# Latent attention on one Trainium2 core: rounding the next weights behind both copies of a period, with the fifth split one period later

**Trace summary.** One profiled execution on the slowest core, in us unless ns is written; L12 is line 12 of the kernel. 1 busy time (PEld: TensorE's weight loads), 2 busy tenths in 40 slices (PEclk: granted clock), 3 DMA queues, 4 the chain that ended last, 5 costly groups with the idle time before them and its releaser, 6 DMA issues.

```text
span 1739.0 us, 25519 instructions
## 1 busy us (share of the span) xinstructions
PE 1658.9 (95%) x9824; PEld 1330.6 (77%) x9824; DVE 1076.0 (62%) x1680; ACT 717.7 (41%) x1084; POOL 90.7 (5%) x130
## 2 busy tenths in 40 slices
PE   5979999999999999999989999999999999999897
PEld 2768787888888868777668888888887778876686
DVE  8899877666566765565656554455675564566443
ACT  4423434332333334444443332233556674644431
POOL 0063210000000000000000000000000000000000
PEclk9989999999999989999989999999999999999998
DMA  9342662334443444333222222322322211221131
GB/s 350 100 113 75 230 217 97 145 133 152 174 145 127 155 142 163 130 128 103 70 79 80 98 84 101 102 96 78 103 104 74 73 54 62 85 80 38 59 123 49
DMA packets 48821, 198.79 MB, mean 114 GB/s; under 512 B 8112, under 2 KB 13072, under 8 KB 35424
## 3 DMA queue, kind: packets, MB, share of 16 engines
q1 hardware_dynamic: 36064, 154.52, 25.7%
q0 software_dynamic: 12672, 43.10, 7.4%
HBM read 192.71 MB, written 4.23 MB: 113 GB/s over the span
## 4 chain that ended last, share of the span: by engine, by line
PE 81%; DVE 6%; ACT 5%; issue 5%; DMA 2%; POOL 1%; SPq 1%; DVEq 0%; ACTq 0%; POOLq 0%
PE ps L530 24%; PE ps L532 23%; PE ps L531 23%; ACT w_hi L987 2%; PE ps L636 2%; PE ps L649 2%; PE ps L661 2%; DMA ada<-in_ada_k 1%; PE ps L804 1%; DVE w_lo L1467 1%; ACT pw L1098 1%; PE ps L597 1%; POOL Mtz L347 1%; PE ps L780 1%; DVE nt L1625 0%
## 5 line engine op out<-in xcount | busy, mean ns | idle before, releaser
L530 PE MATMUL ps<-xn_hi,w_lo 128*128 128x512 f32 x1248 | 501.9, 402 | 13.0 <-DVE xn_lo L1617 8.7
L532 PE MATMUL ps<-xn_hi,w_hi 128*128 128x512 f32 x1248 | 489.6, 392 | 0.0
L531 PE MATMUL ps<-xn_lo,w_hi 128*128 128x512 f32 x1248 | 489.2, 392 | 0.0
L1467 DVE TENSOR_TENSOR w_lo<-raw,w_hi 128x2048 fp32r<-128x2048 f32 (+4 forms) x146 | 309.5, 2121 | 185.1 <-ACT w_hi L987 184.9
L987 ACT ACTIVATE w_hi<-raw 128x2048 fp32r<-128x2048 f32 (+4 forms) x147 | 260.9, 1775 | 174.9 <-PE ps L532 165.6
L530 PEld LDWEIGHTS ps<-xn_hi,w_lo 128*128 128x128 f32 x1248 | 236.4, 189 | 70.8 <-issue 19.2
L532 PEld LDWEIGHTS ps<-xn_hi,w_hi 128*128 128x128 f32 x1248 | 235.9, 189 | 50.6
L531 PEld LDWEIGHTS ps<-xn_lo,w_hi 128*128 128x128 f32 x1248 | 236.6, 190 | 44.9
L532 PE MATMUL ps<-act_hi,w_hi 128*128 128x512 f32 x352 | 136.9, 389 | 0.0
L530 PE MATMUL ps<-act_hi,w_lo 128*128 128x512 f32 x352 | 136.9, 389 | 0.0
L531 PE MATMUL ps<-act_lo,w_hi 128*128 128x512 f32 x352 | 136.9, 389 | 0.0
(11 more groups left out here) (399 smaller groups left out, 2434.9 us busy)
## 6 DMA issues: line engine op xcount, KB each, us to landing
raw<-in_weights SPq DMA_DIRECT2D x95, 1024.0 KB, 4.9
adaw<-in_ada_w POOLq DMA_DIRECT2D x64, 512.0 KB, 4.7
raw<-in_weights SPq DMA_DIRECT2D x18, 768.0 KB, 4.1
raw<-in_weights SPq DMA_DIRECT2D x16, 640.0 KB, 3.9
ada<-in_ada_k SPq DMA_DIRECT2D x8, 1024.0 KB, 17.9
rot<-in_ada_w POOLq DMA_DIRECT2D x16, 512.0 KB, 4.8
fbias<-f_dram SPq DMA_DIRECT2D x16, 256.0 KB, 4.1
raw<-in_weights SPq DMA_DIRECT2D x8, 512.0 KB, 3.6
```

The costliest lines, as they stand in the source:

```text
L530: pe.matmul(bank, lo_w, hi_x, start=start, stop=False)
L531: pe.matmul(bank, hi_w, lo_x, start=False, stop=False)
L532: return pe.matmul(bank, hi_w, hi_x, start=False, stop=stop)
L1467: V.tensor_tensor(w_lo[:, slot, w], raw[:, slot, w], f32(w_hi[:, slot, w]), ALU.subtract).then_inc(split_lo, 1)
```

**Starting point.**

- median of 3 runs: 1742.33 us (1740.4 to 1746.88)
- the profiled execution's own time: 1740.67 us
- its span, first to last instruction: 1739.0 us
- what lies around the span: 1.67 us
- TensorE busy (PE): 1658.9 us, 95%
- VectorE busy (DVE): 1076.0 us, 62%
- ScalarE busy (ACT): 717.7 us, 41%
- mean granted clock of TensorE: 0.983 of full speed

**Reference program.**

```python
def chunk_causal_softmax_attention(q, k, v):
    ...
        z = jnp.einsum("bhqd,bshd->bhqs", q_blk, k).astype(jnp.float32) * scale
        p = jax.nn.softmax(jnp.where(allowed, z, -jnp.inf), axis=-1)
        return jnp.einsum("bhqs,bshd->bqhd", p.astype(v.dtype), v)
...
        y_sb = jnp.einsum("bsc,cd->bsd", o_sb * jax.nn.silu(gate_sb), w_o_sb[l])
...
        g = jax.nn.sigmoid(gate_logits + b_gate[l]).reshape(b, s, N_BRANCH, D_MODEL)
        merged = g[:, :, 0, :] * y_sb + g[:, :, 1, :] * y_mla
```

**Change tried.** ScalarE does both copies of a period in a row, and the split behind them; before, the split stood between them. The fifth split, of chunk `g1_1`, moves from period 12 to period 13, on ScalarE and on VectorE, since both read the table. VectorE's order within a period is as before, and so is TensorE's program. The merges behind periods 4, 6, 9 and 12 stay where they are.

```diff
-SPLIT_AT = (1, 3, 6, 8, 12)
+SPLIT_AT = (1, 3, 6, 8, 13)
...
             if 1 <= n <= pairs:
                 turned_copy(base + 2 * n - 2)
+                turned_copy(base + 2 * n - 1)
             if later:
                 later()
-            if 1 <= n <= pairs:
-                turned_copy(base + 2 * n - 1)
             if n >= 5 and n % 4 == 1:
                 pair = n // 4 - 1
                 gated_hi("gate_mla", pair, omla[pair // 2][:, pair % 2, 0], sg_mla)
```

**Forecast.** TensorE was taken as the bound, busy 79.46 of the stage's 87.0 us, its waits all for ScalarE's copies. Four later splits and the fifth's net cost sum to 3.86: 1742.33 + 3.8 = 1746.1 us, range 1741 to 1749.5.

**Outcome.** New time over old: 1.003, so close to no change.

The changed kernel takes 1747.73 us (median of 20 runs, 1744.02 to 1751.63) where the kernel before takes 1742.53 (20 runs, 1736.88 to 1746.88). The ratio is 1.003, with a 95% interval of 1.0021 to 1.0039: 5.2 us slower, between 3.7 and 6.8. That is within the 0.5% that I had set as the bound of "no change", but clear of zero, so these runs tell much less than 0.5% apart. The lower end lies so near the 3.8 us of my sum that the runs alone hardly show that anything is missing from it; the profile has to. The profiled execution took 1748.96 us, its span 1747.3 us.

The account below looks back on a forecast made before the run.

Parts of the forecast that it names:

- my sum: Costs in the stage, 0.36 + 0.49 + 0.98 + 1.42 + 0.61 = 3.86, taken as 3.8 us slower.
- The second copy: Bringing each period's second copy forward on ScalarE wins nothing, since nobody on the bound waits for it.
- The four later splits: Splits of periods 1, 3, 6, 8 start later, delaying `w_lo` and the next maxima: 0.36, 0.49, 0.98, 1.42 us.
- cover of 0.61 us: ScalarE's idle time before period 4's first copy takes up 0.61 + 0.10 of the split's 1.20 us delay.
- The fifth split: Its move to period 13 wins 2.25 us there and loses 2.86 in period 14; net cost 0.61 us.
- The sum at full clock: 3.8 us slower with clock 1.00 in the stage, TensorE's waits for copies near 11 us instead of 7.1; chance 0.6.
- Loads: SyncE's loads start later behind moved products, most for `omla_1`, 1607.5 to about 1613; some 24 us cover it.
- The clock: Rival: period 14's stall of about 3.2 us halves TensorE's clock for 3.5 us, 1.7 us more, 1747.8; chance 0.16.
- a short fall: Clock low for 3.5 us behind period 14's stall, 5.5 us slower in sum, 1747.8; chance 0.16.

Follow-up runs that it names:

- the order alone: Kernel before with both copies first and the split behind them, the fifth split still in period 12: ratio 1.0036, 6.3 us slower.
- The moved split alone: Kernel before with the fifth split in period 13 but the split still between the copies: ratio 1.0004, no difference.
- the stall was filled: Changed kernel with 13 unused matmuls ahead of period 14's second turn: ratio 1.0021 to the kernel before, 3.7 us slower.
- the third profile: Changed kernel profiled a third time, nothing altered: low clock 3.4 us, the stage's end 5.44 us later than before.
- the two products later: Changed kernel with `w_lo` of `osb_2` and `osb_3` in periods 4 and 7: ratio 1.0032 to the kernel before, 5.6 us slower.
- the fifth product in halves: Changed kernel with the fifth chunk's `w_lo` in two halves, periods 13 and 14: ratio 1.0024 to the kernel before, 4.2 us slower.

**Why the prediction was right, and where it was not.**

The measured median, 1747.73, lies in the range of 1741 to 1749.5, and the class, within 0.5%, is the one given 0.95. The forecast of 1746.1 was 1.6 us low.

**The second copy wins nothing.** Right. No wait of TensorE for a second copy appears or goes.

**The four later splits.** Right, term by term. Expected 0.36, 0.49, 0.98 and 1.42; the second turns of 2, 4, 7 and 9 show 0.34, 0.47, 0.97 and 1.40. Two experiments agree: the order alone keeps all four, and taking the wait for the split away from two products removes their two terms, and the 0.2 us more that the product cost in period 7 before the change. The cover of 0.61 us by ScalarE's idle time in period 4 was there too. What I did not list was that this cover ends in a visible wait of 0.54 us.

**The fifth split.** Right. Expected 2.25 won and 2.86 lost; the table shows 3.18 - 0.94 = 2.24 and 3.78 - 0.94 = 2.84. The maxima of period 14 follow 0.60 us behind `omla`, as worked out, and `w_lo` with `omla` was the whole of their lateness. The moved split alone gave 0.21 us where the same working had said 0.2.

**The sum at full clock.** Right: 3.8 expected, 3.78 at the second turn of 14, and 3.70 at the stage's end when the stall was filled. The waits for copies came to 10.4 us (9.9 and 0.5) where I had said near 11; the wait of period 15, 0.5 us, is missing because the clock was still low there. In the third profile, where it was full again, that wait is back and the sum is 10.9.

**Loads.** Right in that `omla_1`'s split, at 1646.33 after, is later only by what the whole execution is.

**The clock.** This is the step that failed: "The sum without a fall of the clock 0.6; a short fall 0.16". The sum put it at nothing. The mechanism stood among the rivals, with its place, and at 1747.8 its time meets the measured median, in part by luck, since its size was wrong. Its weight was wrong too. Of the profiles with the long stall empty, five of five had the fall; of the three at 2.38 us and below, none had one inside the stage. I had weighed the one row in which 3.30 us of nothing lowered the clock against a stall of 2.10 that did not, and put the case in the middle, when at 3.2 us it was next to the former. As to its size, 1.7 us was worked out for 3.5 us of low clock, and 3.4 us cost 1.65, but the low stretch was 3.4 to 10.2 us long and cost up to 3.70.

The Trainium skill ("TensorE: Matmul & The Clock Gate", section "HAM oscillation — how this bites in real kernels") warns of idle gaps between matmuls, after which the clock is throttled again. The traces agree with the warning at 3.19 us, in four profiles of four. But the gap that its rule names is a little longer than that stall, and in the profile of the order alone the fall came after only 1.9 us of idle TensorE.

What stays open: how often the clock falls in runs without a profile. The changed kernel was 5.2 and 6.1 us slower in two groups of runs, 1.4 and 2.3 more than its sum, which fits a fall in most of them. A run shows only its mean clock over the whole kernel; it agrees, roughly. Beside 0.9824 for 30 runs of the kernel before, it is 0.9807 for the order alone and 0.9789 for the two products later, that is 6 and 12 us more of low clock, each give or take 4. For the fifth product in halves it is 0.9823, no more than before. For the moved split alone it is 0.9814, some 3.5 us more, give or take 2.6, though its profile has no fall in the stage and its time is the same. So the clock may fall behind 2.38 us too in some executions; that is not shown. Nor is it shown what decides when the clock falls and for how long it stays low. The kernel with two products later was 5.6 us slower in its runs and 5.8 at the end of the stage in its profile, the same within the interval.

**What to carry to other kernels.**

Before an instruction is put behind a wait on one engine, ask who waits for that instruction on another, and what is queued behind the waiter there. Here the rounding was the head of a chain through VectorE to the maxima of the next period, and bringing forward a copy that nobody awaited delayed it each time. Work that has no deadline, like the merges, belongs in front of an engine's wait for another, not behind it. And look at the longest wait, not only at the total: with 3.19 us or more in one piece TensorE's clock fell in every profile, with 2.38 us or less in none inside the stage. That is no safe line, since in one profile it fell 1.9 us into the stall.

**What the runs showed that I had not expected.**

An empty stall of 3.19 us lowered TensorE's clock in each of four profiles, one of 3.51 us in its only one, though the matmuls on both sides were dense. For the same stall of 3.19 us the low stretch lasted 3.4, 6.8, 6.8 and 10.2 us, and it began between 2.3 and 4.4 us after the last matmul, in two of the four before TensorE had work again. It cost 1.65 to 3.70 us, up to as much as all the waits that the change had added. And in the one profile of it, matmuls that compute nothing of use, 2.75 us of them in the stall, made the stage 2.7 us shorter. In another place, behind a wait of 1.84 us on top of other pauses (TensorE busy for 4.16 of 6.00 us), the clock fell in two profiles and stayed full in a third, which had the same wait behind the same work: neither the length of the wait nor how busy TensorE was ahead of it decides it alone.
